# Expert blocks of at most 64 tokens computed in whole float32 with the two column halves side by side, in turn with larger blocks that stay split

## The edit

A block of an expert with at most 64 rows is now computed with the unsplit float32 weights straight from `ring`. Its 64 rows need only 64 columns of the array, so the product for output columns 0 to 511 goes to PSUM partitions 0 to 63 and that for columns 512 to 1023 to partitions 64 to 127: two float32 matmuls for a chunk, with the same 64 held columns. The rows are fetched, activated, scaled and added back in a folded layout of 128 x 512 (half a token row on a partition). The loops of all engines become: one large block, then `n_pairs` times a large and a small block, then one large block. The first block of expert 0 is always a large one. Where small blocks are left over they run as large ones; where large ones are left over, empty slots are filled by blocks without rows. The slot of a matrix of a small block is loaded anew once TensorE has used it. The tables of blocks and codes are built for the two kinds; the biases are also kept in halves; the first `gather` waits for the table of codes. Cut to its core (`at(b, per, more)` only computes a semaphore count for a block):

```diff
-            with sp.Fori(0, n_more) as n:
-
-                e = sp.value_load(experts[0:1, bass.ds(n + 1, 1)], min_val=0, max_val=E - 1)
+            n_pairs = sp.value_load(nblocks[0:1, 0:1], min_val=E // 2 - 1, max_val=SLOTS - 2)
+
+            def matrices_of(e, free):
+
                 for j in range(3):
-                    sp.wait_ge(lo_ready, n * SPLIT + (KT * j + KT))
+                    sp.wait_ge(*free(j))
                     sp.dma_start(matrix_at(j), expert_w[j][bass.ds(e, 1)].rearrange("o h p k n -> (o p) h k n"))\
                         .then_inc(w_in_slot[2 * ((GM + j) % 3)], 16)
 
-            sp.wait_ge(lo_ready, n_more * SPLIT + HALF)
+            matrices_of(sp.value_load(experts[0:1, SLOTS + 1:SLOTS + 2], min_val=0, max_val=E - 1), lambda j: (lo_ready, KT * j + KT))
+            with sp.Fori(0, n_pairs) as n:
+                e = sp.value_load(experts[0:1, bass.ds(n, 1)], min_val=0, max_val=E - 1)
+                matrices_of(e, lambda j: (lo_ready, at((n, 1), SPLIT, KT * j + KT)))
+                e = sp.value_load(experts[0:1, bass.ds(n + (SLOTS + 2), 1)], min_val=0, max_val=E - 1)
+                matrices_of(e, lambda j: (s_used, n * 3 + (S_USED + j + 1)))
+
...
+            with pool.Fori(0, n_pairs) as n:
+                es = expert_of(bass.ds(n, 1))
+                cs = code_of(bass.ds(n, 1))
+                pool.wait_ge(s_front, n + S_FRONT)
+                stand(0)
+                pool.dma_start(bias_s[0:8], bias_half_r[bass.ds(es, 1)].rearrange("o a b -> (o a) b")).then_inc(bias_s_in, 16)
+                take(idx_s[:, 0:1], tok_tab_s, bass.ds(cs, 1), half_i)
+                pool.wait_ge(took, n * 6 + (TOOK + 4))
+                stand(1)
+                gather_s()
+
+                bias_of(expert_of(bass.ds(n + (SLOTS + 2), 1)), n + 2)
...
 
-                act.wait_ge(xgt_done, n + 2)
-                if not last:
-                    act.activation(x_hi[:], xt, ACT.Copy).then_inc(xhi_ready, 1)
+                if after == "small":
+                    act.wait_ge(xs_done, b[0] + (XS + 1))
+                    act.activation(xs_t[:], quarters(6), ACT.Copy).then_inc(xs_ready, 1)
+                elif after == "block":
+                    next_x_hi(b)
                 else:
...
+            with act.Fori(0, n_pairs) as n:
+                expert_hi((n, 1), "small")
+                scaled_rows((n, 1), y_sb)
+
+                act.wait_ge(s_used, n * 3 + (S_USED + 1))
+                act.activation(gs_s[:], ps[:, 0], ACT.Sigmoid, scale=1.702).then_inc(sgs_ready, 1)
+                act.wait_ge(hst_done, n + (HST_DONE + 1))
+                act.activation(hs_t[:], quarters(2), ACT.Copy).then_inc(hst_ready, 1)
+                next_x_hi((n, 1))
                 for c in range(NSPLIT):
                     if c == NSPLIT - 1:
-                        scaled_rows(n, y_sb)
-                    hi_free(SPLIT + c, n)
-                    if c == 0:
-                        act.wait_ge(w_in_slot[2 * GM], n * 16 + (base[GM] + 32))
-                    act.activation(split_w(c, 0), ring[:, GM, c], ACT.Copy).then_inc(hi_ready, 1)
-
-            expert_hi(n_more, last=True)
...
                     if i == 0:
                         last.then_inc(up_half, 1)
 
-                if not last_block:
-                    pe.wait_ge(xg_in, n * 16 + 16)
+                if after == "block":
+                    pe.wait_ge(xg_in, at(b, 16, 16))
                     gathered_transposes((0,))
+                elif after == "small":
+                    pe.wait_ge(xs_in, b[0] * 16 + 16)
+                    for k in range(4):
...
                         gathered_transposes((1,))
-                        pe.wait_ge(bias4_in, n * 16 + 32)
+                        pe.wait_ge(bias4_in, at(b, 16, 32))
                         bias_rows(0)
+                    elif h == 0 and after == "small":
+                        pe.wait_ge(bias_s_in, b[0] * 16 + 16)
+                        for j in range(2):
+                            last = pe.matmul(ps[:, j], sel_s[:, j], bias_s[:], start=True, stop=False)
+                        last.then_inc(s_front, 1)
+                if b[0] is not None:
+                    pe.wait_ge(ys_ready, b[0] + YS)
                 for k in range(KT):
                     c = GU + k
-                    pe.wait_ge(lo_ready, n * SPLIT + (c + 1))
+                    pe.wait_ge(lo_ready, at(b, SPLIT, c + 1))
...
-            with pe.Fori(0, n_more) as n:
-                expert(n)
-            expert(n_more, last_block=True)
+            def half_block(n):
+
+                def columns(bank, j, x):
+
+                    pe.wait_ge(w_in_slot[2 * ((GM + j) % 3)], n * 32 + (base[(GM + j) % 3] + 48))
+                    for c in range(KT):
+                        for i in range(2):
+                            last = pe.matmul(ps[i * HP:(i + 1) * HP, bank], x[:, c % HALF, c // HALF * HP:(c // HALF + 1) * HP],
+                                             ring[:, (GM + j) % 3, c, i * 512:(i + 1) * 512], start=(j == 2 and c == 0), stop=(c == KT - 1))
+                    last.then_inc(s_used, 1)
+
+                pe.wait_ge(xs_ready, n + (XS + 1))
+                columns(0, 0, xs_t)
+                columns(1, 1, xs_t)
+                pe.wait_ge(xg_in, n * 16 + 32)
+                gathered_transposes((0,))
+                pe.wait_ge(hids_ready, n + (HS + 1))
+                hk = hid_s[:, :].rearrange("t (p k) -> t k p", k=HALF)
+                for k in range(HALF):
+                    last = pe.transpose(quarters(2)[:, k], hk[:, k], ident[:])
+                last.then_inc(hst_done, 1)
+                gathered_transposes((1,))
+                pe.wait_ge(bias4_in, n * 16 + 48)
+                bias_rows(0)
+                pe.wait_ge(hst_ready, n + (HST_READY + 1))
+                pe.wait_ge(y_ready, n * 2 + 4)
+                columns(4, 2, hs_t)
+
+            expert((None, 0), "block")
+            pe.wait_ge(sel_s_ready, SEL_S)
+            with pe.Fori(0, n_pairs) as n:
+                expert((n, 1), "small")
+                half_block(n)
+            expert((n_pairs, 1), "end")
 
...
+            dve.tensor_tensor(by_block(there), cnt_b, ef[:, 96:100].unsqueeze(1).to_broadcast([P, E, CAP]), ALU.is_gt)
+            link(dve.tensor_tensor(by_block(is_s), cnt_b, ef[:, 100:104].unsqueeze(1).to_broadcast([P, E, CAP]), ALU.is_lt))
+            link(dve.memset(is_s[:, 0:1], 0.0))
+            link(dve.tensor_tensor(is_s, is_s, there, ALU.mult))
+            link(dve.tensor_tensor(is_b, there, is_s, ALU.subtract))
+            dve.tensor_tensor_scan(r_s, ones[:], is_s, 0.0, ALU.mult, ALU.add)
+            link(dve.tensor_tensor_scan(r_b, ones[:], is_b, 0.0, ALU.mult, ALU.add))
+            n_s, n_b = r_s[:, E * CAP - 1:E * CAP], r_b[:, E * CAP - 1:E * CAP]
+            sc = [extra[:, 7, 488 + i:489 + i] for i in range(5)]
+            link(dve.scalar_tensor_tensor(out=sc[0].bitcast(I32), in0=n_s, scalar=-1.0, in1=n_b, op0=ALU.add, op1=ALU.add))
+            link(dve.tensor_scalar(sc[0].bitcast(I32), sc[0].bitcast(I32), 1, None, ALU.arith_shift_right))
+            link(dve.tensor_copy(sc[1], sc[0].bitcast(I32)))
+            link(dve.scalar_tensor_tensor(out=sc[2], in0=n_b, scalar=-2.0, in1=sc[1], op0=ALU.add, op1=ALU.max))
+            dve.tensor_copy(nblocks[0:1, 0:1], sc[2][0:1]).then_inc(codes_ready, 1)
+            link(dve.tensor_tensor(sc[3], n_s, sc[2], ALU.min))
+            link(dve.scalar_tensor_tensor(out=sc[4], in0=n_b, scalar=float(SLOTS), in1=sc[3], op0=ALU.add, op1=ALU.subtract))
...
+            def expert_lo(b, after):
 
...
+            with dve.Fori(0, n_pairs) as n:
+                expert_lo((n, 1), "small")
+                dve.wait_ge(sgs_ready, n + (HS + 1))
+                dve.tensor_tensor(gs_s[:], ps[:, 0], gs_s[:], ALU.mult).then_inc(gss_ready, 1)
+                dve.wait_ge(s_used, n * 3 + (S_USED + 2))
+                dve.tensor_scalar(up_s[:], ps[:, 1], 8.0, -6.0, ALU.min, ALU.max).then_inc(ups_ready, 1)
+                dve.wait_ge(gss_ready, n + (HS + 1))
+                dve.wait_ge(ups_ready, n + (HS + 1))
+                dve.scalar_tensor_tensor(out=hid_s[:], in0=gs_s[:], scalar=CLIP, in1=up_s[:], op0=ALU.min, op1=ALU.mult).then_inc(hids_ready, 1)
+                next_x_lo((n, 1))
+                next_lo((n, 1))
```

More of the change, by code:

```diff
@@ L52, in build_layer @@
     NSPLIT = 6
-    MAXB = 50
-    N_MORE = MAXB - E
+    SLOTS = 32
+    HP = P // 2
     GU = 2 * KT
@@ L79, in quarters @@
             return ps[:, bank, :].rearrange("p (c f) -> p c f", c=4)
-        resid = sb("resid", [P, NT, D])
+        with ExitStack() as rows_only:
+            resid = rows_only.enter_context(nc.sbuf_tensor("resid", [P, NT, D], F32))
+        bias_s = sb("bias_s", [P, 512], F32R)
+        xg_s, gs_s, up_s, y_s = (sb(n, [P, 512]) for n in ("xg_s", "gs_s", "up_s", "y_s"))
+        xs_t, hs_t = (sb(n, [P, 4, P]) for n in ("xs_t", "hs_t"))
```

(160 more changed lines are left out.)

161 lines of the change are left out of this document (80 added, 81 removed).

## The computation

```python
def moe_ffn(hn, w_router, b_router, w_gate, b_gate, w_up, b_up, w_down, b_down):
    xt = hn.reshape(n_tok, D)                       # 512 tokens of 1024
    logits = xt @ w_router + b_router               # 32 experts
    top_logit, top_e = lax.top_k(logits, TOP_K)     # 4 experts for each token
    gate = jax.nn.softmax(top_logit, axis=-1)
    # the 2048 (token, expert) rows are sorted by expert, in blocks of up to 128 rows
    def expert_block(args):
        xblk, e = args
        gt = jnp.minimum(xblk @ w_gate[e] + b_gate[e], SWIGLU_LIMIT)
        up = jnp.clip(xblk @ w_up[e] + b_up[e], -SWIGLU_LIMIT, SWIGLU_LIMIT)
        hid = (up + 1.0) * (gt * jax.nn.sigmoid(SWIGLU_ALPHA * gt))
        return hid @ w_down[e] + b_down[e]
    yb = lax.map(expert_block, (xb, block_e))       # each weight matrix is 1024 x 1024
    out = segment_sum(yb * row_gate, row_tok)       # back to the tokens

def reference(...):
    h = x + hybrid_mixer(rmsnorm(x))                # gated delta rule and RG-LRU heads
    h = h + memory_cross_attention(rmsnorm(h), rmsnorm(mem))
    h = h + moe_ffn(rmsnorm(h))
    return rmsnorm(h)
```

## Where the time went without the edit

| | |
|---|---|
| measured, median of 3 | 1705.5 us |
| span of the profiled execution | 1703.2 us |
| PE busy | 1658.7 us (97%) |
| DVE busy | 1438.4 us (84%) |
| ACT busy | 1270.1 us (75%) |
| POOL busy | 607.2 us (36%) |
| DMA | 476.19 MB, mean 280 GB/s |
| loads of each of the three expert matrices | 32, 4096.0 KB each |
| chain that ended last | PE 87%; DVE 7%; ACT 2% |

### Profiler output for the unedited kernel

One profiled execution on the slowest core, in us unless ns is written; L12 is line 12 of the kernel. 1 busy time (PEld: TensorE's weight loads), 2 busy tenths in 40 slices (PEclk: granted clock), 3 DMA queues, 4 the chain that ended last, 5 costly groups with the idle time before them and its releaser, 6 DMA issues.

```text
span 1703.2 us, 24465 instructions
## 1 busy us (share of the span) xinstructions
PE 1658.7 (97%) x8015; PEld 1365.1 (80%) x8015; DVE 1438.4 (84%) x1548; ACT 1270.1 (75%) x1452; POOL 607.2 (36%) x567
## 2 busy tenths in 40 slices
PE   9999898999999999999999999999999999999996
PEld 6778697787788888888888888888888888888885
DVE  5558887753369999999999999999999999999997
ACT  4553664563455888888888888888888888888885
POOL 4453751000025432434433344334333243443423
PEclk9999999999999999999999999999999999999998
DMA  7322000222037999999999999999999999999993
GB/s 259 124 90 82 27 1 26 99 99 99 16 131 315 381 384 353 383 361 386 384 363 377 363 380 382 375 363 371 377 382 381 357 379 366 382 381 358 379 356 109
DMA packets 53385, 476.19 MB, mean 280 GB/s; under 512 B 9991, under 2 KB 11144, under 8 KB 28770
## 3 DMA queue, kind: packets, MB, share of 16 engines
q1 hardware_dynamic: 42000, 450.69, 65.0%
q0 software_dynamic: 11152, 24.92, 6.5%
q10 hardware_dynamic: 194, 0.06, 0.0%
HBM read 461.24 MB, written 23.08 MB: 284 GB/s over the span
## 4 chain that ended last, share of the span: by engine, by line
PE 87%; DVE 7%; ACT 2%; issue 2%; POOL 1%; DVEq 0%; POOLq 0%
PE ps L1595 32%; PE ps L1637 20%; PE ps L1183 10%; PE ps L1581 7%; PE ps L1356 4%; PE ps L1570 2%; PE ps L1622 2%; PE ps L1547 2%; DVE wf L1704 2%; PE ps L1290 1%; PE ps L1278 1%; PE ps L1426 1%; ACT wf L710 1%; DVE ring L1896 1%; DVE wsp L2015 1%
## 5 line engine op out<-in xcount | busy, mean ns | idle before, releaser
L2015 DVE TENSOR_TENSOR wsp<-ring,wsp 128x1024 fp32r<-128x1024 f32 x512 | 600.0, 1218 | 16.3 <-ACT wsp L1035 16.2
L592 POOL TENSOR_TENSOR guard<-guard 1x1 f32<-1x1 f32 x190 | 207.0, 1089 | 666.1 <-ACT extra L1103 291.4
L1035 ACT ACTIVATE wsp<-ring 128x1024 fp32r<-128x1024 f32 x388 | 386.5, 1051 | 69.6 <-PE ps L1581 53.4
L1595 PE MATMUL ps<-wsp,x_hi 128*128 128x512 f32 x1152 | 308.1, 389 | 0.6 <-DVE wsp L2015 0.6
L2015 DVE TENSOR_TENSOR wsp_b<-ring,wsp_b 128x1024 fp32r<-128x1024 f32 x256 | 301.0, 1216 | 0.0
L1595 PEld LDWEIGHTS ps<-wsp,x_hi 128*128 128x128 f32 x1152 | 216.1, 188 | 46.2 <-DVE wsp L2015 1.0
L1035 ACT ACTIVATE wsp_b<-ring 128x1024 fp32r<-128x1024 f32 x194 | 202.0, 1058 | 31.4 <-PE ps L1637 16.0
L1595 PE MATMUL ps<-wsp,x_lo 128*128 128x512 f32 x576 | 177.5, 389 | 0.0
L710 ACT ACTIVATE wf<-ring 128x1024 fp32r<-128x1024 f32 x80 | 84.3, 1055 | 112.1 <-PE ps L1183 60.1
L1183 PE MATMUL ps<-act_hi,wf 128*128 128x512 f32 x512 | 162.2, 398 | 4.2 <-issue 2.2
L1704 DVE TENSOR_TENSOR wf<-ring,wf 128x1024 fp32r<-128x1024 f32 x64 | 84.4, 1324 | 95.1 <-ACT wf L710 95.1
(11 more groups left out here) (388 smaller groups left out, 2967.6 us busy)
## 6 DMA issues: line engine op xcount, KB each, us to landing
ring<-in_w_gate_dram SPq DMA_DIRECT2D x32, 4096.0 KB, 15.6
ring<-in_w_up_dram SPq DMA_DIRECT2D x32, 4096.0 KB, 14.4
ring<-in_w_down_dram SPq DMA_DIRECT2D x32, 4096.0 KB, 12.9
ring<-in_w_in_dram SPq DMA_DIRECT2D x6, 2048.0 KB, 11.8
ring<-in_w_ckv_dram SPq DMA_DIRECT2D x4, 2048.0 KB, 10.6
ring<-in_w_out_dram SPq DMA_DIRECT2D x2, 2048.0 KB, 10.1
ring<-in_w_cq_dram SPq DMA_DIRECT2D x2, 2048.0 KB, 10.3
ring<-in_w_co_dram SPq DMA_DIRECT2D x2, 2048.0 KB, 9.9
```

The lines of the kernel that those rows point to most:

```text
L592: return pool.tensor_tensor(guard[:, i:i + 1], guard[:, 0:1], guard[:, 0:1], ALU.mult)
L1035: act.activation(split_w(c, 0), ring[:, m, k], ACT.Copy).then_inc(hi_ready, 1)
L1595: last = pe.matmul(ps[:, 2 * j + i], xp[:, k * P:(k + 1) * P], split_w(c, part)[:, i * 512:(i + 1) * 512], start=False, stop=(k == KT - 1 ...
L2015: dve.tensor_tensor(split_w(c, 1), ring[:, (GM + c // KT) % 3, c % KT], split_w(c, 0), ALU.subtract).then_inc(lo_ready, 1)
```

## Measured

Faster: a run takes 4.5% less time than it did.

The changed kernel takes 1627.6 us in the median (1626.7 to 1631.26) beside 1705.22 us for the kernel before on the same chip: a ratio of 0.9549, interval 0.9535 to 0.9562. That is 4.5% faster, or 77.6 us.

The account below looks back on a forecast made before the run. TensorE set the pace before; with the change the DMA queues would bind at 65.5 us a pair. 6.1 us less per pair, 15 times, saves 92 us, less 2 us or so for table code and prologue: 1615 us, range 1572 to 1665.

Parts of the forecast that it names:

- one forecast of a rate: DMA queues in the pairs: 393 GB/s at saturation, 427 GB/s while two loads overlap; 65.5 us taken per pair.
- one of the bytes: Weight loads in the pairs: the weights do not shrink, so about 26.8 MB must land per pair.
- the fixed costs: Outside the pairs: the longer table code and the prologue cost 2 us or so.
- That the halves overlap: Small-block products: both column halves run beside each other, so a chunk costs 0.88 us and 24 chunks 21.1 us.
- the strongest way to be slower: Small blocks: float32 halves do not overlap, 46 us a block, kernel near 1860 us; slower by over 0.2% had 0.17.
- TensorE's time for a pair: One large and one small block: TensorE alone needs 61 us instead of 71.6, the small block about 25.
- transposes, bias rows and the wait for the hidden vector: Small block on TensorE: these bring its 21.1 us of products to about 25 us.
- The queues as the new bottleneck: In the pairs: the bottleneck moves from TensorE to the DMA queues; a pair takes 65.5 us, 6.1 us less.
- the rate seen while two loads overlapped: DMA queues: at 427 GB/s the 26.8 MB of a pair take 63 us.
- the rate implied by the share: DMA queues: 377 GB/s at a share of 0.96 implies 393 GB/s, so a pair takes 68 us.
- over half is not paid out: In the pairs: over half of what TensorE saves does not reach the kernel time, because the DMA queues bind.

## Looking back

### Why the prediction was right

The forecast was 1615 us in a range of 1572 to 1665; the measured time is 1627.6 us. Both the mechanism and, within 13 us, the size came out as forecast; one forecast of a rate and one of the bytes were off in ways that cancel, and the fixed costs were too small.

**Main cause.** A small block in whole float32 needs 24.4 us of TensorE (60.2 for a pair less 35.8) where a split block needs 35.8 us, because two 64-column products run beside each other; and the loads of the weights, whose bytes stay the same, take back almost half of that. A pair of blocks took 71.6 us, needs 60.2 us of TensorE now, and takes 65.6 us. With 2 MB of a pair's 25 MB of weights not loaded, the pair falls to 60.15 us and the kernel from 1627.6 to 1551.6 us; with 6 MB not loaded, the pair stays at 60.20 us. With the two halves issued one after the other instead of in turn, it takes 1756.8 us, 3% more than the kernel before.

**That the halves overlap.** The prediction took 0.88 us for a chunk (128 rows of a weight matrix, both column halves) from a float32 matmul of full width, and named as the strongest way to be slower that the halves do not overlap. In the trace a matrix of eight chunks, both halves, takes 7.04 us, 0.88 us a chunk: the second half costs nothing. The Trainium skill, "TensorEngine Tiling (Array Packing)", under "Theoretical Speedup", gives up to twofold for a dimension of at most 64. By that, the trace agrees: with the halves one after the other, records (the profile writes two for a float32 matmul) follow each other every 0.43 us within a half, so 16 matmuls would be 13.8 us one by one.

**TensorE's time for a pair.** Forecast 61 us, measured 60.2 us where nothing else binds. For transposes, bias rows and the wait for the hidden vector the prediction allowed 3.9 us beside the products of a small block; they came to 3.3 us (24.4 less 21.1), of which that wait is 1.00 us.

**The queues as the new bottleneck.** Forecast 65.5 us for a pair, between 63 us at the rate seen while two loads overlapped and 68 us at the rate implied by the share. Measured 65.15 us for one pair at 403 GB/s and a share of 1.00, which is 26.3 MB, and 65.55 us in the mean of the last 14 pairs (from 657.5 us to 1575.2 us, at 401 GB/s). This term was right, with some luck in the size: the forecast had 26.8 MB for a pair, 2% too many (the small blocks fetch and add back fewer rows, and all transfers fell from 476.2 to 468.7 MB), and 65.5 us for them means 409 GB/s, 2% more than was measured. Only 6.1 of the 11.4 us that TensorE saves on a pair reach the end time. That is over half; the prediction's words that over half is not paid out do not fit its own 6.1 of 10.6 us either. In the pair measured, the wait for the gate matrix of the large block is 3.4 us of the loss, and 1.9 us more is the low granted clock that follows it (0.84 over 10 us), which the prediction did not name. It is no separate cost: where the clock stayed at 1.00 the pair was as long (65.0 to 65.6 us) and the next wait longer (4.2 us), and with the wait gone the clock is 1.00.

The Trainium skill, "DMA: Bandwidth & Descriptors", under "Where 436 GB/s comes from", gives about 358 GB/s as the limit for one core, half of what one stack of the memory gives to two, and says that it binds such loads. This kernel runs on one core, and the limit does not show: the core kept 401 GB/s in the mean of 14 pairs, and already 377 before. By the page's figure a pair would have taken 26.3 MB / 358 GB/s = 73 us, an estimate, and nothing would have been gained.

**What was mis-sized: the fixed costs, 2 us forecast.** The forecast added up to 1703.2 - 92 + 2 = 1613.2 us for the profiled span, which is 1624.8 us. Of these 11.6 us, 6 lie in the late start and 6 in the pairs, 5 of them in the first, less 0.6 us at the end. (The 12.6 us between 1615 and the median hold 1 us of rounding and spread.)
- The expert stretch starts late: the bias rows of the first block's up product come at 551.0 us instead of 542.9 us, 8.1 us later. About 3.2 us is the longer table code on VectorE between the count of rows and the next split (5.5 us instead of 2.4 us). 1.4 us is the first block itself, whose first 24 matmuls run at a lower clock after the gap. The other 3.5 us have built up earlier, in a part that has the same work, 2.3 us of them in the first 200 us; no run looked into it.
- The first pair brings almost nothing: it takes 70.7 us, because the rows of the first small block are requested right behind the first large block's result and need 15.2 us among the 4 MB loads. TensorE stands 7.2 us. With this fetch put ahead of that result, its request came only 2.2 us earlier, but the rows landed after 9.6 us; the pair took 61.7 us and the kernel 1622.3 us.

So the budget between the two profiled spans is 8.0 us later at the start of the first pair, 0.9 us gained in it, 84.9 us in the other 14 (1002.6 us of before against 917.7 us), and 0.6 us at the end: 78.4 us, the difference of 1703.2 and 1624.8.

### What to carry to other kernels

When DMA is at a share of 0.96 beside a bound engine, work out what the queues allow before counting the engine's saving: here they gave 6 us of 11. Take the rate from a stretch in which two loads overlap and from the mean rate over its share, and put the forecast between the two (here 427 and 393 GB/s, measured 401). Small matmuls that are to run beside each other should alternate in program order: here that was worth 129 us. A small fetch that an engine will soon wait for should be issued ahead of stores that are needed later: here that took 5 to 8 us off. The first such fetch can stay exposed where the later ones are hidden.

### What the runs showed that was not expected

- Issuing the halves in two runs of eight did not serialise them. With the eight chunks of each matrix issued first for one half of the columns and then for the other, the time of about four records was saved at each change of half (seven weight loads in 1.3 us instead of three; 22.64 us for 64 records of 0.43 us). The Trainium skill, "TensorE: Matmul & The Clock Gate", under "Step-by-step: what each phase is for", says that matmuls stay in program order and only weight loads are pulled ahead. With a strict order of starts only the last record of one half could overlap with the first of the next, 0.43 us a change; the total shows some 1.6 us a change ((27.5 - 22.64) / 3, with 27.5 us for 64 records one by one). The totals do not fit that order; whether the matmuls themselves begin early, or the records hide something else, stays open.
- With TensorE idle for 3.4 us once in 65 us, the granted clock over a pair is 0.97, and with that wait gone it is 1.00. The slower matmuls added half of the wait's time again to TensorE's work (1.9 us), but nothing to the pair, as the queues set its length.
- The load of 4 MB takes 18.8 to 21.1 us to land when the queues are always full, and 12.9 to 15.6 us when they are nearly so. The rate rose by 7% only (377 to 403 GB/s).
- A fetch of a few rows lands as late as the queues are full: the same first request of a small block, made at 596.0 us, took 15.3 us beside 4 MB loads and 5.0 us where the loads of the small block's matrices were halved.
